# Modulation blocks and the gates of the matrix memory moved into the middle of projections and between the heads' steps

## The chip, the cores and the metric

The kernel runs on one core of one Trainium2 chip, in one launch, in float32. The metric is the device time of an execution in microseconds (us); lower is better. Engines go by these names: TensorE (PE) multiplies matrices, VectorE (DVE) and ScalarE (ACT) work on whole tiles, GpSimd (POOL) does additions, products and small transfers, SyncE (SP) issues the loads of the weights.

## The reference, cut to what matters

A transformer block of its own comes first (attention, an MLP with 4096 hidden columns, a gated addition of a per-layer embedding). Its 256 tokens of 1024 numbers then go, with 256 tokens of context, through a second model of two layers. Each of these layers is modulated by a vector c: a matrix of 1024 x 3072 makes a shift, a scale and a gate. The first of them is the one that the change touches: latent attention on one side, a matrix memory of four heads (mLSTM) in two directions on the other.

```python
def second_block(x, c, ctx, c_ctx, ...):
    h_lat, h_ctx = x, ctx
    for layer in range(DEPTH_2):
        w_mod, b_mod = mods[layer]
        shift_l, scale_l, gate_l = jnp.split(jax.nn.silu(c) @ w_mod + b_mod, 3, axis=-1)
        u_lat = rmsnorm_2(h_lat, norms[layer]) * (1 + scale_l[:, None]) + shift_l[:, None]
        ...
        h_lat = h_lat + gate_l[:, None] * y_lat
    return rmsnorm_2(h_lat, final_norm)

def combine(a, h, mo, z):      # end of the first layer's mixer
    hm = head_rmsnorm(merge_heads(h) * sigmoid(mo), norm)
    return (jnp.concatenate([merge_heads(a), hm], axis=-1) * jax.nn.silu(z)) @ w_out
```

Here a is the output of the latent attention, h that of the matrix memory, and mo and z are columns of the layer's projection u @ w_in (512 and 1024 of them; z00 is the half of z that belongs to a, z01 the half that belongs to h). The code of combine is given here by its formulas.

## The kernel before, in words

**Tiles.** Tokens lie in tiles of 128, two for the 256 tokens and four with the context. A large projection is computed as three products of split halves (HALVES: hi x hi, hi x lo, lo x hi), so that a tile of 128 tokens and 512 columns takes 24 matmuls over the eight steps of the inner dimension; te_project_steps, te_tm and te_fm issue them through the line numbered L500.

**Weights.** Every weight matrix is cut into chunks of 1 MB in the order of _chunks (L79). SyncE loads them one after another into landing slots (wraw), two of them once the first block is done. ScalarE then casts the high half (ac_split, L1033) and VectorE computes the remainder (ve_split, L1443) into one of two pairs of buffers. A slot is free for the next load when VectorE has computed the remainder of its chunk; a chunk that is used raw (the modulation weights "mod m", uq and ukv) frees its slot when TensorE has used it. _use_order (L156) says in which order the chunks are used; its table "ahead" puts a modulation block in front of a named chunk. From that _landings (L176) plans by program which load waits for what, and after which chunk's use each split follows (SPLITS_AFTER). Each engine's program then calls ac_after or ve_after at that place. A queue is in order: an engine that waits at one instruction does nothing that stands behind it.

**Modulation.** The weights of the modulation come in twelve blocks of 512 columns, 0 to 5 for the first layer, 6 to 11 for the second. For a block te_mods (L575) runs 2 x 32 small matmuls on the raw chunks, ve_mods copies the row (L1504), and po_mods writes it to DRAM in four small DMAs (L2037). Columns are read back and transposed (te_modulation_columns, L643, and ve_modulation_columns); the gate rows are loaded by po_load_gates (L2064, L2065) and spread by eight matmuls (te_modulation_gates, through the helper of L635), added in ve_modulation_gates. In the kernel before, blocks 4 to 7 stand in front of the norm of the second model's first layer (um0, in te_latents), block 8 behind the projections cq and ckv, block 9 behind mv, and blocks 10 and 11 behind z01.

**The matrix memory.** te_mlstm projects mq, mk and mv; VectorE applies a convolution to mq and mk. TensorE adds up the log forget gates (gb); VectorE makes rows of gates (ga), TensorE transposes them (ga_rows, L868), VectorE runs a maximum along the rows, and TensorE transposes that back (mrow). For each of four heads TensorE computes decays (two banks) and scores (four banks), ScalarE the weights by exponentials, VectorE the masks and the weighted scores (L1819), TensorE the values of four tiles (L622), and VectorE divides each by its denominator (L1829 to L1842). Behind all heads stand the projection mo with a Sigmoid on ScalarE, products on VectorE, the norm of the heads (L1863 to L1876, GpSimd L2179 to L2224), the projections z00 and z01 with a Silu on ScalarE (L1352), products on VectorE and GpSimd (ve_cat, po_cat), a turn of the product by transposes, and the output projection out00, out01. Sigmoid and Silu are not used between the heads' exponentials. The last layer's norm (um1) follows: GpSimd adds the gated product to the tokens (po_mix_in), then loads the gates, then takes the norm's factor (stats) and scales.

**Banks.** A matmul writes one of eight PSUM banks. Ring objects hand them out; a bank is taken again when the engine that read it has released it (K.empty).

Of the kernel before, what the change touches and what calls it, by code (L numbers as in the profile page):

```python
# [9 lines left out]
ALU = mybir.AluOpType  # L10
# [64 lines left out]
def _chunks():  # L75
# [43 lines left out]
    mods(4, 4)  # L119
    tm("ckv", "l0_w_in", eo[1], eo[3], ((eo[7], eo[8]),))  # L120
    mods(8, 1)
# [148 lines left out]
class Kit:  # L270


    def __init__(self, nc, ctx, ins, out):
# [44 lines left out]
        self.mod_ring, self.up_ring = Ring(2, 6, 3, 6, 3, 6, 3, 6, 3, 6, 3, 6), Ring(4, 5, 6, 7)  # L318
# [47 lines left out]
        self.selneg = self.arena[0:4, at:at + 4 * P]  # L366
        self.pads = [self.carve(4 * 512, 2, 384)[0], self.carve(4 * 512 + 768, 2, 384)[0]]
# [148 lines left out]
def te_tm(K, name, tiles, ready, n=512):  # L516

    for _ in te_tm_steps(K, name, tiles, ready, n=n):
        pass
# [244 lines left out]
def te_ple(K):  # L764
# [15 lines left out]
    for c in range(2):  # L780
        te_tm(K, f"pg{c}", range(2), lambda i: [K.turned(("h", i, 1))])
    for m in (4, 5):
        te_mods(K, m)


def te_latents(K):
    t = K.t
    te_modulation_columns(K, 0)
    for m in (6, 7):
        te_mods(K, m)  # L790
    te_norm_turn(K, "um0", 4, D)
    te_modulation_gates(K, 0, (0, 1))
# [3 lines left out]
    te_mods(K, 8)  # L796
# [33 lines left out]
def te_mlstm_front(K, h):  # L830

    t = K.t
    for d in range(2):
        u = te_bank(K, K.ml_dec.next(), ("dec", h, d))
        if h == 0 and d == 0:
            t.wait_ge(K.sem("selneg_in"), 16)
        te_products(K, u.ps, [(K.selneg[:, h * P:(h + 1) * P], K.xn[0:4, d, 0:512])]).then_inc(K.full[u.b], 1)
    for s_ in range(4):
        c0 = 0 if s_ < 2 else 256
        u = te_bank(K, K.ml_st.next(), ("st", h, s_), empties=0)  # L840
        if h and s_ == 0:
            t.wait_ge(K.sem("ml_weighted"), 8 * h)
        te_products(K, u.ps[:, c0:512], [(K.mkT[:, h, s_ * P:(s_ + 1) * P], K.mqT[:, h, c0:512])]).then_inc(K.full[u.b], 1)


def te_mlstm(K):
    t = K.t
    all_u = lambda _: []
    te_fm(K, "mq", range(4), all_u, 0, 512)
    te_fm(K, "mk", range(4), all_u, 0, 512)  # L850
    u = te_bank(K, K.gemm.next(), ("gb",))
    gbp = u.ps[:, 0:32].rearrange("p (t d h) -> p t d h", t=4, d=2)
    t.wait_ge(K.sem("log_forget"), 1)
    for i in range(4):
        for d in range(2):
            if d == 0:
                src = [(j, "ones") for j in range(i)] + [(i, "tri_u")]
            elif i < 2:
                src = [(i, "tri_l")] + [(j, "ones") for j in range(i + 1, 2)]
            else:  # L860
                src = [(0, "ones"), (1, "ones"), (i, "tri_l")] + [(j, "ones") for j in range(i + 1, 4)]
            m = te_products(K, gbp[:, i, d, :], [(K.sqc(n_), K.glog[:, j, d, :]) for j, n_ in src])
    m.then_inc(K.full[u.b], 1)
# [6 lines left out]
    te_tm(K, "mv", range(4), all_u)  # L870
    te_mods(K, 9)
# [11 lines left out]
    for h in range(ML_H):  # L883
        if h + 1 < ML_H:
            te_mlstm_front(K, h + 1)
# [11 lines left out]
def te_cat(K, layer, tiles, tile0):  # L897

    for c in range(2):
        te_tm(K, f"z{layer}{c}", tiles, lambda i: [])  # L900
# [1506 lines left out]
```

## Time and profile before

| | |
|---|---|
| time, median of 3 runs | 1244.55 us (1243.85 to 1245.34) |
| profiled execution, its own time | 1245.57 us |
| its span | 1244.2 us |
| mean granted clock of TensorE | 0.885 |
| TensorE busy | 1028.7 us, 83% |
| VectorE busy | 550.6 us, 44% |
| ScalarE busy | 433.3 us, 35% |
| GpSimd busy | 206.9 us, 17% |
| shares of the chain of waits | TensorE 72%, VectorE 7%, ScalarE 7%, DMA 6%, issue 4%, GpSimd 4% |
| moved by DMA | 134.09 MB, mean 108 GB/s |

The span runs from the first to the last instruction of one profiled execution; its own time adds what lies around that. A share is busy time over the span, so it mixes stretches with different limits. The chain of waits starts at the last instruction and goes back, at each step, to what released it, or to the instruction ahead of it on its engine; its pieces add up to the span. The granted clock of TensorE stands in tenths of full speed or as a mean; 1.00 is 2.4 GHz.

### The profile page before, as it was taken

To read this page: it belongs to the slowest core of one execution; us is meant where nothing else is said; L and a number is where in the kernel's file an instruction comes from. 1 tells how busy PE (TensorE), PEld (TensorE's weight loads), DVE (VectorE), ACT (ScalarE), POOL (GpSimd) and SP (SyncE) were. 2 spreads that over 40 slices of the span, in tenths; PEclk is the share of its full clock that TensorE was granted. 3 is DMA by queue.
4 is the path that set the end of the run, shared out by engine and by line. 5 is a ranking of instruction groups with operands and counts; after the bars stand their busy time and mean duration, and the time that the engine had idled before them with its cause. 6 is when DMAs were issued, how large, how long until landed. Compare 5 with 4: busy or idle time off the path is not lost.

```text
span 1244.2 us, 14755 instructions
## 1 busy us (share of the span) xinstructions
PE 1028.7 (83%) x6042; PEld 831.0 (67%) x6042; DVE 550.6 (44%) x855; ACT 433.3 (35%) x695; POOL 206.9 (17%) x244
## 2 busy tenths in 40 slices
PE   3998849999995758876999967699496897888986
PEld 3886638899984536743878734488375676666765
DVE  3556244444445414204536734634233433565643
ACT  4446324344443414324542131223123426321442
POOL 3500023011002332220000000013033000650001
PEclk9999878999996856888999867799788797999988
DMA  8631274565655380323002230012514022114040
GB/s 300 225 110 68 68 246 135 181 200 172 201 186 170 116 273 2 105 68 100 2 2 69 73 130 0 1 58 86 196 35 138 17 88 82 35 40 159 7 135 34
DMA packets 83782, 134.09 MB, mean 108 GB/s; under 512 B 4841, under 2 KB 42651, under 8 KB 83460
## 3 DMA queue, kind: packets, MB, share of 16 engines
q1 hardware_dynamic: 79520, 120.54, 29.6%
q0 software_dynamic: 3184, 8.08, 2.0%
q10 hardware_dynamic: 1012, 4.53, 1.1%
q8 instruction: 48, 0.79, 0.3%
q14 instruction: 18, 0.15, 0.0%
HBM read 132.04 MB, written 1.10 MB: 107 GB/s over the span
## 4 chain that ended last, share of the span: by engine, by line
PE 72%; DVE 7%; ACT 7%; DMA 6%; issue 4%; POOL 4%; POOLq 0%; ACTq 0%; DVEq 0%
PE banks L500 34%; PE banks L635 9%; PE banks L733 8%; PE banks L752 7%; PE banks L622 4%; PE banks L603 3%; DMA wraw<-in_l_w_mod 3%; ACT w_hi L1033 2%; PE banks L610 2%; DVE w_lo L1443 2%; PE banks L575 1%; PE banks L548 1%; POOL arena L2211 1%; ACT uT_hi L1070 1%; ACT probs L1051 1%
## 5 line engine op out<-in xcount | busy, mean ns | idle before, releaser
L1443 DVE TENSOR_TENSOR w_lo<-wraw,w_hi 128x2048 fp32r<-128x2048 f32 (+3 forms) x73 | 167.2, 2291 | 260.4 <-ACT w_hi L1033 260.4
L1033 ACT CAST w_hi<-wraw 128x2048 fp32r<-128x2048 f32 (+3 forms) x73 | 135.6, 1858 | 242.5 <-PE banks L500 196.2
L500 PE MATMUL banks<-w_hi,uT_hi 128*128 128x512 f32 (+2 forms) x464 | 183.6, 396 | 8.9 <-DVE w_lo L1443 5.8
L500 PE MATMUL banks<-w_lo,uT_hi 128*128 128x512 f32 (+2 forms) x464 | 181.0, 390 | 0.0
L500 PE MATMUL banks<-w_hi,uT_lo 128*128 128x512 f32 (+2 forms) x464 | 180.7, 389 | 0.0
L500 PEld LDWEIGHTS banks<-w_hi,uT_hi 128*128 128x128 f32 x464 | 90.7, 196 | 27.9 <-issue 11.4
L500 PE MATMUL banks<-uT_hi,w_hi 128*128 128x256 f32 (+1 forms) x264 | 94.1, 356 | 14.3 <-DVE arena L1942 7.0
L500 PEld LDWEIGHTS banks<-w_hi,uT_lo 128*128 128x128 f32 x464 | 90.2, 194 | 16.9
L500 PEld LDWEIGHTS banks<-w_lo,uT_hi 128*128 128x128 f32 x464 | 90.7, 195 | 15.9
L500 PE MATMUL banks<-uT_lo,w_hi 128*128 128x256 f32 (+1 forms) x264 | 90.2, 342 | 0.0
L500 PE MATMUL banks<-uT_hi,w_lo 128*128 128x256 f32 (+1 forms) x264 | 90.1, 341 | 0.0
L575 PE MATMUL banks<-wraw,csilu 128*32 128x128 f32 x672 | 35.3, 379 | 60.3 <-DMA wraw<-in_l_w_mod 58.9
L733 PE MATMUL banks<-uT_hi,w_hi 128*128 128x256 f32 x256 | 73.5, 287 | 3.8 <-DVE uT_lo L1456 3.8
L733 PE MATMUL banks<-uT_lo,w_hi 128*128 128x256 f32 x256 | 73.4, 287 | 0.0
L733 PE MATMUL banks<-uT_hi,w_lo 128*128 128x256 f32 x256 | 73.3, 286 | 0.0
L575 PEld LDWEIGHTS banks<-wraw,csilu 128*32 128x32 f32 x672 | 26.3, 151 | 68.3 <-DMA wraw<-in_l_w_mod 38.7
L500 PEld LDWEIGHTS banks<-uT_hi,w_hi 128*128 128x128 f32 x264 | 53.1, 201 | 25.1 <-issue 12.4
L1116 ACT ACTIVATE probs<-banks,stats 128x256 f32<-128x256 f32 (+1 forms) x80 | 44.8, 561 | 71.9 <-DVE stats L1523 41.3
L622 PE MATMUL banks<-arena,probsT 128*128 128x128 f32 x448 | 63.1, 277 | 0.0
L548 PE MATMUL banks<-sq,xn 128*128 128x128 f32 x132 | 30.0, 385 | 38.2 <-ACT xn L1060 30.7
L635 PE MATMUL banks<-arena 64*128 64x128 f32 (+4 forms) x360 | 52.3, 346 | 8.4 <-DVE arena L1922 5.9
L1443 DVE TENSOR_TENSOR w_lo<-H,w_hi 128x2048 fp32r<-128x2048 f32 x16 | 37.1, 2320 | 46.3 <-ACT w_hi L1033 46.3
(245 smaller groups left out, 1864.0 us busy)
## 6 DMA issues: line engine op xcount, KB each, us to landing
wraw<-in_l_w_in SPq DMA_DIRECT2D x26, 1024.0 KB, 5.2
wraw<-in_l_w_mod SPq DMA_DIRECT2D x21, 1024.0 KB, 5.2
wraw<-in_w_up SPq DMA_DIRECT2D x11, 1024.0 KB, 5.3
wraw<-in_w_down SPq DMA_DIRECT2D x11, 1024.0 KB, 5.1
wraw<-in_l_w_out SPq DMA_DIRECT2D x8, 1024.0 KB, 5.0
wraw<-in_w_in SPq DMA_DIRECT2D x6, 1024.0 KB, 7.5
H<-in_w_up SPq DMA_DIRECT2D x5, 1024.0 KB, 5.5
H<-in_w_down SPq DMA_DIRECT2D x5, 1024.0 KB, 5.0
```

The costliest lines, as they stand in the source:

```text
L500: m = t.matmul(u.ps[:, 0:n], l[x], r[y], start=(kc + k + j == 0), stop=(kc == kparts - 1 and k == kn - 1 and j == 2))
L548: m = t.transpose(u.ps[:, j * P:(j + 1) * P], src[:, (j0 + j) * P:(j0 + j + 1) * P], K.ident)
L575: mm = t.matmul(u.ps[32 * j:32 * j + 32, 0:P], K.csilu[:, 4 * kc + k, :], w[:, k, j * P:(j + 1) * P], start=(kc + k == 0), stop=(kc + k == 4))
L603: t.matmul(u.ps[:, 0:w], o.q(h, qt), o.k(h, w), start=True, stop=True).then_inc(K.full[u.b], 1)
L610: m = t.transpose(u.ps[:, j * P:(j + 1) * P], K.probs[:, at, j * P:(j + 1) * P], K.ident)
L622: m = t.matmul(out.ps[:, (h % 4) * P:(h % 4 + 1) * P], K.probsT[:, at, j * P:(j + 1) * P], o.val(h, j), start=(j == 0), stop=(j == nj - 1))
L635: m = K.t.matmul(o, l, r, start=(i == 0), stop=(i == len(terms) - 1))
L733: m = t.matmul(u.ps[:, f * S:(f + 1) * S], w[x][:, k, f * P:(f + 1) * P], K.uT[y][:, k, 0:S], start=(k + j == 0), stop=(k == KT - 1 and j ...
L752: m = t.matmul(u.ps, hid[x][:, k, i * P:(i + 1) * P], w[y][:, k, :], start=(c == 1 and k + j == 0), stop=(c == 8 and k == 3 and j == 2))
L1033: a.copy(K.halves(name)[0], K.raw(name)).then_inc(K.sem("weights_hi"), 1)
L1116: a.activation(K.probs[:, (base + n) % 4, 0:w], u.ps[:, 0:w], ACT.Exp, bias=mins[i], scale=-1.0, accum_out=sums[:, i:i + 1]).then_inc(K.em ...
L1443: v.tensor_tensor(lo, K.raw(name), hi.bitcast(F32), ALU.subtract).then_inc(K.sem("weights_lo"), 1)
```

## The change

Five things are changed; what is computed stays the same.

1. Blocks 4 to 11 of the modulation. Block 4 stands behind ckv, where block 8 stood; 5 in the middle of mq, 6 in the middle of mk, 7 in the middle of mv; 8 and 9 and 10 between the steps of the heads; 11 in the middle of z01. The first layer's columns are made between pg0 and pg1, its gates spread behind mv; the second layer's columns are made between out00 and out01.
2. The forget sums (gb) move into the middle of mq, the transposes ga_rows ahead of mk, and VectorE's running maxima between the convolutions of mk. mrow stands in the middle of mv and takes a bank of another ring.
3. z00 and mo are computed tile by tile, 24 matmuls and one bank for each tile, in 64 steps of three matmuls which te_fill puts between the heads' steps: 12 ahead of the first head, 14 behind the scores of each next head, one each between the values of tiles 1, 2 and 3. All eight tiles take bank 5; the scores, which had four banks, share three (the fourth tile of scores takes the free half of the third's bank).
4. Their sigmoids become exponentials: ScalarE computes exp(-x), GpSimd adds one, VectorE takes the reciprocal. For z00 VectorE multiplies a by the bank, GpSimd by the reciprocal (one buffer, zexp, for the four tiles); for mo VectorE takes four reciprocals (four buffers, moexp) and multiplies h behind the last head.
5. The heads' division takes five VectorE instructions for each tile instead of six. The squares, the factor and the scaling of um1 come earlier in ScalarE's and GpSimd's programs, ahead of out01.1's split and of the gate rows' load; the second layer's gates are spread behind gqk.1.

The diff, cut to its core:

```diff
     tm("cq", "l0_w_in", eo[0], eo[1])
-    mods(4, 4)
     tm("ckv", "l0_w_in", eo[1], eo[3], ((eo[7], eo[8]),))
-    mods(8, 1)
+    mods(4, 1)
...
     fm("mq", "l0_w_in", eo[3], eo[4])
+    mods(5, 1)
     fm("mk", "l0_w_in", eo[4], eo[5])
+    mods(6, 1)
     tm("mv", "l0_w_in", eo[5], eo[6])
+    mods(7, 1)
+    tm("z00", "l0_w_in", eo[8], eo[8] + 512)
+    mods(8, 2)
     tm("mo", "l0_w_in", eo[6], eo[7])
-    mods(9, 1)
-    for c in range(2):
-        tm(f"z0{c}", "l0_w_in", eo[8] + 512 * c, eo[8] + 512 * c + 512)
+    mods(10, 1)
+    tm("z01", "l0_w_in", eo[8] + 512, eo[9])
+    mods(11, 1)
     tm("out00", "l0_w_out", 0, 512)
-    mods(10, 2)
     tm("out01", "l0_w_out", 512, 1024)
...
-    ahead = {1: "up0.0", 2: "up0.0", 3: "ple", 4: "cq.0", 5: "cq.0", 6: "cq.0", 7: "cq.0", 9: "mo.0", 10: "out00.0", 11: "out00.0"}
+    ahead = {1: "up0.0", 2: "up0.0", 3: "ple", 5: "mq.1", 6: "mk.1", 7: "mv.1", 8: "z00.0", 9: "z00.0", 10: "mo.0", 11: "z01.1"}
...
+        self.zexp = self.rtmp[:, :, :].rearrange("p a b -> p (a b)")
+        self.moexp = [self.arena[:, at + (4 + 4 * i) * P:at + (8 + 4 * i) * P] for i in range(2)] + [self.presplit[:, i, :] for i in range(2)]
...
+def te_tile_steps(K, name, tiles, ring):
+    t = K.t
+    for it in tiles:
+        u = te_bank(K, ring.next(), (name, it))
+        for kc in range(2):
+            chunk = f"{name}.{kc}"
+            w = K.halves(chunk)
+            if it == tiles[0]:
+                t.wait_ge(K.sem("weights_lo"), SPLIT_NO[chunk] + 1)
+            for k in range(4):
+                l = [x[:, 4 * kc + k, it * P:(it + 1) * P] for x in K.uT]
+                for j, (x, y) in enumerate(HALVES):
+                    m = t.matmul(u.ps, l[x], w[y][:, k, :], start=(kc + k + j == 0), stop=(kc + k + j == 6))
...
+                yield
...
-    te_tm(K, "mv", range(4), all_u)
-    te_mods(K, 9)
-    u = te_bank(K, K.gemm.next(), ("mrow",))
+    te_fm(K, "mk", range(4), all_u, 0, 512, lambda: te_mods(K, 6))
+    mv = te_tm_steps(K, "mv", range(4), all_u)
+    te_fill(mv, 16)
+    te_mods(K, 7)
+    u = te_bank(K, K.turn.next(), ("mrow",))
...
+    te_fill(mv, 16)
+    te_modulation_gates(K, 0, (0, 1))
...
+    K.ml_dec, K.ml_st, K.ml_out = Ring(0, 1), Ring(2, 3, 4), Ring(6, 7)
+    side = itertools.chain(te_tile_steps(K, "z00", range(4), Ring(5)), te_tile_steps(K, "mo", range(4), Ring(5)))
+    t.wait_ge(K.sem("selneg_in"), 16)
+    te_mlstm_decays(K, 0)
     t.wait_ge(K.sem("silu_done"), 8)
-    te_mlstm_front(K, 0)
+    te_mlstm_scores(K, 0)
+    te_fill(side, 12)
+    te_mods(K, 8)
     for h in range(ML_H):
-        if h + 1 < ML_H:
-            te_mlstm_front(K, h + 1)
+        last = h + 1 == ML_H
+        if not last:
+            te_mlstm_decays(K, h + 1)
         for i in range(4):
...
+            te_mlstm_values(K, h, i)
+            if i in (1, 2):
+                te_fill(side, 1)
+        if not last:
+            te_mlstm_scores(K, h + 1)
+            if h != 1:
+                te_mods(K, 9 + h // 2)
+            te_fill(side, 14)
+    te_fill(side, 64)
...
+def ac_side(K, n):
+    if n < 4:
+        ac_exp_z(K, n)
+    else:
+        u = K.uses[("mo", n - 4)]
+        K.a.wait_ge(*K.stands(("mo", n - 4)))
+        K.a.activation(K.moexp[n - 4], u.ps, ACT.Exp, scale=-1.0).then_inc(K.empty[u.b], 1)
+    if n == 2:
+        ac_after(K, "z00.0")
+    if n == 3:
+        ac_after(K, "z00.1")
+    if n == 6:
+        ac_after(K, "mo.0")
+    if n == 7:
+        ac_after(K, "mo.1")
...
+    ac_mlstm_weights(K, 0, 0)
+    ac_exp_z(K, 0)
+    ac_mlstm_weights(K, 0, 1)
+    for h in range(ML_H - 1):
+        ac_mlstm_weights(K, h + 1, 0)
+        ac_side(K, 2 * h + 1)
+        ac_mlstm_weights(K, h + 1, 1)
+        if h != 1:
+            ac_mods(K, 9 + h // 2)
+        ac_side(K, 2 * h + 2)
+    ac_side(K, 7)
...
     for h in range(ML_H):
...
         if h + 1 < ML_H:
             ve_masked(K, h + 1)
+        if h < 2:
+            ve_over_z(K, 2 * h)
         for i in range(4):
...
+            ve_mlstm_head(K, h, i)
+        if h + 1 < ML_H:
+            ve_mlstm_weights(K, h + 1, 0)
+            if h != 1:
+                ve_mods(K, 9 + h // 2)
+            if h < 2:
+                ve_times_z(K, 2 * h + 1)
+            ve_mlstm_weights(K, h + 1, 1)
+            if h < 2:
+                ve_over_z(K, 2 * h + 1)
+            if h == 0:
+                ve_times_z(K, 2)
+                ve_after(K, "z00.0")
+            else:
+                ve_after(K, "z00.1" if h == 1 else "mo.0")
+    ve_after(K, "mo.1")
...
+def ve_times_z(K, i):
+    v, u = K.v, K.uses[("z00", i)]
+    v.wait_ge(K.sem("z_exp"), i + 1)
+    v.tensor_tensor(K.a_tm[:, i, :], K.a_tm[:, i, :], u.ps, ALU.mult).then_inc(K.empty[u.b], 1)
...
+def ve_over_z(K, i):
+    v = K.v
+    v.wait_ge(K.sem("z_opened"), i + 1)
+    v.reciprocal(K.zexp, K.zexp).then_inc(K.sem("z_open"), 1)
...
-    po_mods(K, 9)
+    po_mods(K, 6)
+    po_mods(K, 7)
+    for i in range(4):
+        po_open(K, ("z00", i), K.zexp, "z_opened")
+        g.wait_ge(K.sem("z_open"), i + 1)
+        g.wait_ge(*K.taken_out(("z00", i)))
+        g.tensor_tensor(K.a_tm[:, i, :], K.a_tm[:, i, :], K.zexp, ALU.mult).then_inc(K.sem("gated_first"), 1)
+        if i < 2:
+            po_mods(K, 8 + i)
+    for i in range(4):
+        po_open(K, ("mo", i), K.moexp[i], "mo_opened")
+        if i == 1:
+            po_mods(K, 10)
...
     po_mix_in(K, 0, range(4))
+    po_rstd(K, "um1", D)
+    po_scale(K, "um1", tiles, D)
     po_load_gates(K, 1)
```

## Rows read from the trace of the kernel before

Times are us from the span's start unless a heading says otherwise.

**Rows 1.** The chain of waits, 425 to 484: start us, us, what (x pieces).
```profile
430.06 7.10 DMA wraw<-in_l_w_mod
...
461.08 1.04 POOL stats L2019
...
475.77 7.12 PE banks L635 x8
```

**Rows 2.** ScalarE's timeline, 434 to 464: start us, us, line, operation.
```profile
438.13 1.06 ACT L1051 ACTIVATE probs<-H 128x1024 f32<-128x1024 f32 x1
```

**Rows 3.** The chain of waits, 600 to 1000.
```profile
635.65 0.86 PE banks L603 x2
...
639.61 2.69 PE banks L622 x24
...
643.03 43.80 PE banks L500 x192
...
696.35 23.34 PE banks L500 x96
...
732.30 8.20 PE banks L635 x10
...
758.29 0.67 DVE probs L1819
...
763.05 8.52 PE banks L635 x16
...
809.53 65.57 PE banks L500 x288
...
907.21 45.41 PE banks L500 x192
```

**Rows 4.** TensorE's timeline, 686 to 733; in brackets the idle time before, its releaser.
```profile
694.49 1.87 PE L868 MATMUL banks<-sq,ga_ 128*4 128x128 f32 x8 [1.64 <-DVE ga_ L1774]
...
719.61 1.08 PE L575 MATMUL banks<-wraw,csilu 128*32 128x128 f32 x32
...
729.43 1.93 PE L575 MATMUL banks<-wraw,csilu 128*32 128x128 f32 x32 [8.74 <-DMA wraw<-in_l_w_mod]
```

**Rows 5.** Windows: stretch, us, busy PE PEld DVE ACT POOL, clock, DMA, GB/s.
```profile
762.00:772.00 10.00, 8.95 (x22) 5.02 (x22) 2.84 (x8) 2.34 (x7) 0.00 (x0) 0.54 0.00 0
...
810.00:832.00 22.00, 22.00 (x98) 18.18 (x98) 4.28 (x4) 5.38 (x6) 1.04 (x1) 1.00 0.16 49
```

**Rows 6.** The chain of waits, 874 to 908.
```profile
879.87 5.22 DMA wraw<-in_l_w_mod
...
895.46 0.70 DVE presplit L1476
```

**Rows 7.** TensorE's timeline, 952 to 979.
```profile
962.09 1.94 PE L548 MATMUL banks<-sq,xn 128*128 128x128 f32 x8 [9.31 <-ACT xn L1060]
...
974.41 3.78 PE L635 MATMUL banks<-probsT,sel 2*128 2x512 f32 x4
```

**Rows 8.** ScalarE by line and form: busy us, mean ns | idle before.
```profile
L1033 ACT CAST w_hi<-wraw 128x2048 fp32r<-128x2048 f32 x68 | 129.2, 1901 | 216.0 <-PE banks L500 169.8 <-PE banks L752 30.3 <-DMA wraw<-in_w_up 7.8
...
L1352 ACT ACTIVATE probs<-banks 128x512 f32<-128x512 f32 x12 | 7.2, 598 | 17.4 <-PE banks L500 17.4
```

**Rows 9.** VectorE by line and form: busy us, mean ns | idle before.
```profile
L1443 DVE TENSOR_TENSOR w_lo<-wraw,w_hi 128x2048 fp32r<-128x2048 f32 x68 | 159.6, 2348 | 234.9 <-ACT w_hi L1033 234.9
...
L1840 DVE TENSOR_SCALAR arena<-banks,stats 128x128 f32<-128x128 f32 x16 | 5.6, 351 | 0.6
...
L1742 DVE TENSOR_TENSOR arena<-banks,sq 128x512 f32<-128x512 f32 x8 | 5.5, 688 | 4.8 <-PE banks L635 4.8
...
L1544 DVE RECIPROCAL stats<-stats 128x4 f32<-128x4 f32 x20 | 3.4, 170 | 0.1
...
L1837 DVE RECIPROCAL stats<-stats 128x2 f32<-128x2 f32 x16 | 2.7, 166 | 0.5
```

**Rows 10.** VectorE's timeline, 840 to 853.
```profile
841.24 1.52 DVE L1876 TENSOR_TENSOR arena<-arena,stats 128x512 f32<-128x512 f32 x1 [2.99 <-POOL stats L2224]
```

More of the change, by code:

```diff
@@ L513, in te_fill, with te_tm @@
         next(steps, None)
-def te_tm(K, name, tiles, ready, n=512):
-    for _ in te_tm_steps(K, name, tiles, ready, n=n):
+def te_tm(K, name, tiles, ready, n=512, between=None):
+    steps = te_tm_steps(K, name, tiles, ready, n=n)
+    if between:
+        te_fill(steps, 4 * len(tiles))
+        between()
+    for _ in steps:
         pass
@@ L1039, in ac_after, with ac_mods @@
         ac_split(K, p)
+def ac_mods(K, m):
+    for k in range(2):
+        ac_after(K, f"mod{m}.{k}")
 def ac_squares(K, name, srcs, width, ready, junk=None):
@@ L1341, in ac_cat @@
 def ac_cat(K, layer, tiles, tile0):
     a = K.a
-    for c in range(2):
+    for c in (0, 1) if layer else (1,):
         ac_after(K, f"z{layer}{c}.0")
+        if layer == 0:
+            ac_mods(K, 11)
         for i in tiles:
@@ L1359, in ac_cat @@
         ac_after(K, f"out{layer}{c}.0")
+        if layer == 0 and c:
+            ac_squares(K, "um1", [K.H[:, i, :] for i in range(4)], D, [[(K.sem("mixed_in"), 5 + i)] for i in range(4)])
         ac_after(K, f"out{layer}{c}.1")
@@ L1367, in ac_gla @@
     tiles = [K.H[:, i, :] for i in range(4)]
-    ac_squares(K, "um1", tiles, D, [[(K.sem("mixed_in"), 5 + i)] for i in range(4)])
     ac_norm_turn(K, "um1", tiles, D, K.uT, [i * P for i in range(4)], [K.freed["out01.1"]], modulated=True)
@@ L1504, in ve_mods @@
     v.tensor_copy(K.modrow[:, :], u.ps[:, 0:P]).then_inc(K.empty[u.b], 1)
+    for k in range(2):
+        ve_after(K, f"mod{m}.{k}")
 def ve_attention(K, names, results, during=None):
@@ new lines, in ve_mlstm_weights @@
+def ve_mlstm_weights(K, h, d):
+    v = K.v
+    for s_ in range(4):
+        wl = K.xn[:, s_ % 2, 512:1024]
+        u = K.uses[("st", h, s_)]
+        at = -256 if s_ == 3 else 0
+        v.wait_ge(K.sem("ml_weights"), 8 * h + 4 * d + s_ + 1)
+        if d == 0:
+            v.wait_ge(*K.stands(("st", h, s_)))
+        if h and s_ == 0:
+            v.wait_ge(*K.stands(("num", h - 1, 3)))
+        for c0, c1 in ML_RANGES[d][s_]:
+            m = v.scalar_tensor_tensor((K.probs, K.probsT)[d][:, s_, c0 * P:c1 * P], u.ps[:, c0 * P + at:c1 * P + at], ML_D ** -0.5,
+                                       wl[:, c0 * P:c1 * P], ALU.mult, ALU.mult)
+        m.then_inc(K.sem("ml_weighted"), 1)
@@ L1881, in ve_cat @@
     halves = (K.a_tm, K.h_tm) if layer == 0 else (K.g_out, K.na_out)
-    for c in range(2):
+    for c in (0, 1) if layer else (1,):
         ve_after(K, f"z{layer}{c}.0")
+        if layer == 0:
+            ve_mods(K, 11)
         for i in tiles:
@@ L2229, in po_cat @@
     halves = (K.a_tm, K.h_tm) if layer == 0 else (K.g_out, K.na_out)
-    for c in range(2):
+    for c in (0, 1) if layer else (1,):
         for i in tiles:
```

366 lines of the change are left out of this document (184 added, 182 removed).

## The prediction

> **What bounds the kernel now.** I read the chain of waits first, then TensorE's timeline with its gaps, the granted clock by windows, and last the prices by form. The chain shows TensorE as the usual end of a wait, with four exceptions, and the change touches all of them. At the start of the second block it runs through loads of the modulation weights, the copies of their rows to DRAM and GpSimd's load of the gate rows, until 475.77, then through eight gate matmuls of 7.12 us to 482.89 [rows 1]; the inputs of the norm had been squared long before, at 439.2 [rows 2]. Before the matrix memory TensorE stands 8.74 us for the second half of block 9 [rows 4]. Inside its heads, from 732.30 to 809.53, it is fed by ScalarE and VectorE in turn, one head's weights taking from 758.29 to 763.05 [rows 3], at a granted clock of 0.54 where the projection behind it has 1.00 [rows 5]. After z01 it waits again for halves of blocks 10 and 11 [rows 6]. So there is time to win in waits, and a second time in the clock.
>
> **The change, part by part.** Terms are differences at the same point of the work; minus is a gain.
>
> (1) Start of the second block. Blocks 4 to 7, their DRAM copies and the gate rows leave the queue in front of the norm; GpSimd's rstd, which starts at 461.08 behind them, no longer waits for them. What is late next is the last square, which ends at 439.19; with 0.5 for the hand-off rstd starts at 439.7, 21.4 earlier, and its own 1.04, a scaling as long as the square, 1.06, and the first transpose follow as before: first transpose near 442, -21.4. The column transpose moves between pg0 and pg1; its rows come from blocks 0 to 3, used in the first block, so it costs a few short TensorE passes, hidden in the wait for pg1's split. The gates leave too: -7.1 [rows 1, 2]. Block 4 takes block 8's old place, at no cost: same instructions, same cover (the norms of cq). Term: **-28.5**.
>
> (2) mq to the first decay, now 643.03 to 732.30, 89.3 us [rows 3]. Gone: block 9 with its wait, 1.08 + 8.74 + 1.93 = 11.7; the 1.6 us wait for ga [rows 4], since mq.1 now runs meanwhile; the slow start of mv behind it, 23.34 for 96 matmuls against a third of 65.57: 1.5 [rows 3]. Added: blocks 5, 6, 7 at 2 x 1.08 each, 6.5 [rows 4]; the gates, eight passes of 0.43 at full clock (the 512-column passes of 0.86 per pair), 3.4; 7.1 if the clock is low [rows 1, 3]. New waits: mv.0 may load only when mod6.0 is used, so VectorE, in order, reaches mv.0's remainder 5.2 + 1.9 + 2.3 = 9.4 us later [rows 6, 8, 9] and only then reads the second ga row. That frees the bank for mk.1's second tile, which TensorE wants after mod6.1 and one tile, 6.6 us: with the copy out of 0.7 and hand-offs +4.7 (by the same steps 1.1 less if the load is 4 us). mod7.1 loads behind mv.1's split, whose convolutions are late by the same: +1.9. [...] Sum -14.8 + 6.5 + 3.4 + 4.7 + 1.9 + 5.8 = **+7.5**.
>
> (3) The heads with z00 and mo. Now 77.2 to 809.53, plus 192 of the 288 matmuls of 65.57, 43.7: 120.9 [rows 3]. After, TensorE's work at full clock: per head, eight 512-column passes of 0.43, four of half that width and forty of 0.112 [rows 3] make 8.8, so 35.2; projections 43.7; blocks 8 to 10, 6.5; together 85.4. Then the waits. All side tiles share bank 5, so tile 1 of z00 (step 9) waits until tile 0 is multiplied out; VectorE does that behind the second direction's weights (2.7, half of 758.29 to 763.05 with hand-offs), which ScalarE starts only behind tile 0's exponential (0.6 [rows 8]): 0.6 + 0.5 + 2.8 + 0.8 = 4.7. Later tiles of z00 cost an exponential and a product each, 1.4, three times; tiles of mo an exponential, 0.7, three times: 6.3. In head 1 VectorE comes late from the split of mo.0 (1.9 + 2.3 after step 28), then masks 1.4 (two of 0.69), reciprocal 0.7 and the first tile, 2 x 0.35 plus three of 0.17 with hand-offs 1.4 [rows 8, 9]: 7.8 us, where TensorE needs the freed bank after 4.6: 3.2. The split of mo.1 stands, on ScalarE, ahead of direction 1's weights and, on VectorE, behind them and a reciprocal: 0.6 + 1.9 + 3.4 + 0.7 + 2.3 = 8.9 after step 32, while TensorE reaches step 37 after 4.1: 4.8. In head 3 the split of z01.0 does what mo.0's did: 2.7. Waits 21.7. Three falls of the clock: 6.9. Sum 114.0, term **-6.9**. The blocks' loads are covered: mod8 to mod10 are issued 9 us or more ahead. GpSimd issues four DMAs for each of them between its additions; I cost them at nothing, as the next tile is some 10 us off by the steps above (35.2 of heads for eight tiles and the blocks), and without that cover they would be part of the third rival.
>
> (4) Rest of mo's gating to the output projection, now 853.2 to 907.2: 54.0 [rows 3]. After: z01 21.9 with block 11 inside, 2.2, loaded 9 us before: 24.0. During it VectorE runs z01.1's split, four reciprocals, four products and the head norms, until 21.3 from the start (now covered by two projections, here by one). Only then comes out00.0's split, 2.3, which releases out00.1's load, 5.2, cast 1.9, remainder 2.3, and in front of these on both engines nothing of the transposes may start: 33.1. From the first copy to the first output matmul it takes 895.46 to 907.2, 11.7 [rows 3, 6]. 44.8: **-9.2**. The two loads of blocks 10 and 11 are gone; a new wait of 9 us on VectorE's queue takes their place.
>
> (5) Last norm. Squares come ahead of the last cast and GpSimd's rstd ahead of three DMA issues: the 9.31 us gap [rows 7] becomes product 0.7, GpSimd's addition, estimated at two of those, 1.3, square 1.1, cast 1.9 (in front of the scaling) and scaling 1.1, with 0.3 for hand-offs: 6.4, -2.9. The gate matmuls, 3.78 [rows 7], run behind gqk.1 at full clock, 1.8: -2.0. Term **-4.9**.
>
> Sum: -28.5 + 7.5 - 6.9 - 9.2 - 4.9 = -42.0. The profiled execution took 1245.57 (span 1244.2), so 1203.6; the median shown is 1.0 lower: **1202.6 us**.
>
> What no row shows: a reciprocal of 128x512. Rows have 0.166 for two elements and 0.170 for four [rows 9], 2 ns an element, so 1.2; one pass as a 128x512 product is 0.69. It can't be below nothing. I take 0.69, since a product of two elements also costs what the reciprocal costs; the upper end adds 0.5 x 8 = 4. The exponential I take as the 0.60 of the sigmoid and Silu [rows 8]. The Trainium skill, VectorE: DVE Perf Modes, "First, the fixed hardware budget", says that the reciprocal runs an iterative divide with a repeat count of 8. Read as eight passes per element, the sum would be 38 higher; the 4 ns between two and four elements speak against that reading.
>
> **Rivals.**
> - *Everything overlaps* (0.15). Nothing in the side work needs a result of its own head, and the clock stays at 1.00 if the side work keeps TensorE going, as it does in 810 to 832 [rows 5]. Then the 28.6 of waits and falls in the heads vanish: 1174. Against it stands the order of VectorE's queue, which (3) walks through.
> - *The heads hide nothing* (0.10). The tile waits chain up behind bank 5 and the heads take what they and the projections take now plus blocks 8 to 10, 120.9 + 6.5: +13.4, 1216.
> - *GpSimd and VectorE collide* (0.07). Twelve additions and products of 128x512 are new on GpSimd in a stretch where it was idle. One product of VectorE beside a GpSimd pass took 1.52 [rows 10] where 0.69 is usual; twelve times 0.83 on the path is +10, 1212.6. The Trainium skill, GPSIMD Engine Reference, "1. Specifications", says that GpSimd shares its SBUF interfaces with VectorE when that reads two SBUF inputs; the row agrees. Against it: most of VectorE's work in the heads has an input in PSUM.
> - *The reciprocal takes eight passes* (0.04). 8 x 0.69 = 5.5, so 4.8 more for each of four in the heads and four before the head norms, all on the path: +38, 1241, no change that counts.
> - *The blocks in the middle starve* (0.04, the other side). Only two landing slots are left and a block needs both, so each of blocks 5 to 11 could stand as block 9's second half does now: seven times 8.74 less the 1.9 counted, +59: 1262, slower. It decides from 42/7 = 6 us a block. Against it: by the loading order most halves are issued a tile or more ahead; only mod7.1 isn't. If the blocks were not in the middle at all, that would be the same time.
>
> **How the numbers follow.** 0.60 is left for the forecast. What a measurement can tell from no change is 0.2%, 2.5 us. The range takes in the forecast's unknowns: without the waits at step 9 and at mo.1 and the three falls it is 16.4 lower, and half of the overlap case belongs there, so 1184; at the upper end "nothing hidden" with the gates at low clock (+3.7) and two more falls (4.6), 1224. Left outside are the reciprocal, the starving blocks and the far half of the overlap: under 2 in 10. Faster by over 0.2%: 0.60 + 0.15 + 0.10 + 0.07, with a little of the reciprocal's spread, 0.93; within: 0.03; slower: 0.04.
>
> **What would show it.** Right: first transpose of the norm near 442, mq near 614, gap before mk.1's second tile about 4 us released by VectorE's copy of the ga row; a gap of 4 to 5 us at z00's second tile released by VectorE's product; one of about 5 us at mo's second half released by mo.1's remainder; the transposes before the output projection starting some 9 us after z01's end. Wrong: no gaps in the heads (then the overlap case), TensorE waiting on DMA in blocks 5, 6, 8 to 11 (starving), reciprocals of over 1.2 us, or products of VectorE at 1.5 us beside GpSimd. If mq doesn't start by 620, step (1) is wrong.

## The result, and the profile after

The changed kernel takes **1234.47 us** (median of 4 runs, 1232.38 to 1236.75) where the kernel before took 1244.2 in the same comparison: ratio **0.992, 95% interval 0.990 to 0.995**. The forecast was 1202.6, with a range of 1184 to 1224. The direction was right; of the 42 us a quarter came. The profiled execution has a span of 1231.4 us, 12.8 less than before, and the stages compare like this (the points are read from TensorE's timeline; the heads end with the last matmul of mo or z00, every other stage where the next begins):

| stage | before, us | after, us | difference | forecast term |
|---|---|---|---|---|
| start to mq's first matmul | 643.0 | 610.2 | -32.9 | -28.5 |
| mq to the first decay | 89.1 | 93.1 | +4.0 | +7.5 |
| heads, mo and z00 | 121.2 | 134.2 | +13.1 | -6.9 |
| to the output projection | 53.5 | 56.2 | +2.6 | -9.2 |
| to the end | 337.4 | 337.8 | +0.4 | -4.9 |

The first two stages together came out 7.9 us better than forecast. Of what is missing, 20.0 us lie in the third stage, 11.8 in the fourth and 5.3 in the fifth. For the third and the fourth, the chain of waits of the changed kernel shows what was waited for (start us, us, what):

```profile
610.15 11.14 PE banks L506 x48
...
703.28 8.07 PE banks L670 x12
...
730.45 3.26 DVE rtmp L2023
...
750.70 3.27 DVE rtmp L2023
...
765.30 3.26 DVE rtmp L2023
...
786.44 3.34 DVE rtmp L2023
...
842.26 6.47 DVE arena L1921 x2
848.74 6.43 DVE presplit L1921 x2
...
872.99 5.12 DMA wraw<-in_l_w_out
```

L2023 and L1921 are VectorE's reciprocals, for z00 and for mo. They fill 13.1 us of the chain in the heads and 12.9 behind mo; the kernel before has reciprocals of two and four elements only [rows 9]. VectorE's groups by line and form, from 700 to 880, have their price:

```profile
L2023 DVE RECIPROCAL rtmp<-rtmp 128x512 f32<-128x512 f32 x4 | 13.4, 3344 | 0.0
L1921 DVE RECIPROCAL arena<-arena 128x512 f32<-128x512 f32 x2 | 6.6, 3320 | 0.0
L1921 DVE RECIPROCAL presplit<-presplit 128x512 f32<-128x512 f32 x2 | 6.5, 3296 | 0.0
...
L2016 DVE TENSOR_TENSOR arena<-arena,banks 128x512 f32<-128x512 f32 x4 | 2.7, 685 | 5.3 <-ACT rtmp L1427 5.3
```

A reciprocal of 128x512 takes 3.3 us, 4.8 times the product of the same size in the last row; the forecast had taken it at the product's 0.69, because reciprocals of two and four elements cost no more than products of that size [rows 9]. TensorE's timeline has the waits of the heads (idle before and its releaser in brackets):

```profile
721.54 0.79 PE L549 MATMUL banks<-w_hi,uT_hi 128*128 128x512 f32 x1 [4.71 <-DVE arena L2016]
734.95 0.58 PE L670 MATMUL banks<-arena,probs 128*128 128x129 f32 x1 [3.01 <-DVE arena L2009]
...
756.77 0.50 PE L549 MATMUL banks<-w_hi,uT_hi 128*128 128x512 f32 x1 [2.98 <-DVE arena L2016]
769.81 1.66 PE L670 MATMUL banks<-arena,probs 128*128 128x129 f32 x6 [5.87 <-DVE arena L2009]
...
791.99 0.80 PE L549 MATMUL banks<-w_hi,uT_hi 128*128 128x512 f32 x1 [6.90 <-DVE w_lo L1552]
797.63 0.50 PE L549 MATMUL banks<-w_hi,uT_hi 128*128 128x512 f32 x1 [0.69 <-ACT arena L1411]
...
832.03 0.94 PE L670 MATMUL banks<-arena,probs 128*128 128x129 f32 x6 [3.57 <-DVE arena L2009]
```

The places are those that the forecast named (z00's second tile, head 1, mo's second half, head 3). Where a reciprocal stands in front, the wait is new (734.95) or 1.6 to 2.7 us longer than forecast (756.77, 769.81, 791.99). With two more waits of 1.41 and two of 0.69 the stage has 31.9 us of waits; the forecast had 21.7.

### The profile page after: what moved, and what is told of

Read it like the earlier page. It is cut to its first block, busy times and chain, and to the rows that moved or that the text cites. A ratio compares the mean times of both kernels' runs of the same rounds, so it can differ in the third digit from the quotient of the medians.

```text
span 1231.4 us, 14759 instructions
## 1 busy us (share of the span) xinstructions
PE 1011.6 (82%) x6042; PEld 824.0 (67%) x6042; DVE 575.2 (47%) x849; ACT 431.4 (35%) x694; POOL 222.4 (18%) x254
## 4 chain that ended last, share of the span: by engine, by line
PE 67%; DVE 11%; ACT 8%; issue 5%; POOL 4%; DMA 4%; ACTq 0%; POOLq 0%; DVEq 0%
PE banks L506 27%; PE banks L670 8%; PE banks L768 8%; PE banks L787 7%; PE banks L657 4%; PE banks L549 3%; PE banks L638 3%; ACT w_hi L1098 3%; PE banks L645 2%; DVE w_lo L1552 2%; PE banks L610 1%; DMA wraw<-in_l_w_mod 1%; DVE rtmp L2023 1%; POOL arena L2393 1%; DVE arena L1967 1%
## 5 line engine op out<-in xcount | busy, mean ns | idle before, releaser
L506 PE MATMUL banks<-w_hi,uT_hi 128*128 128x512 f32 (+2 forms) x400 | 158.6, 397 | 7.3 <-DVE w_lo L1552 5.8
L506 PE MATMUL banks<-w_lo,uT_hi 128*128 128x512 f32 (+2 forms) x400 | 155.9, 390 | 0.0
L506 PE MATMUL banks<-w_hi,uT_lo 128*128 128x512 f32 (+2 forms) x400 | 155.4, 389 | 0.0
L506 PEld LDWEIGHTS banks<-w_hi,uT_hi 128*128 128x128 f32 x400 | 78.3, 196 | 22.9 <-issue 9.2
L506 PEld LDWEIGHTS banks<-w_hi,uT_lo 128*128 128x128 f32 x400 | 78.0, 195 | 14.3
L506 PEld LDWEIGHTS banks<-w_lo,uT_hi 128*128 128x128 f32 x400 | 78.4, 196 | 13.3
L583 PEld LDWEIGHTS banks<-sq,xn 128*128 128x128 f32 x132 | 21.2, 194 | 57.7 <-issue 44.0
L657 PEld LDWEIGHTS banks<-arena,probsT 128*128 128x128 f32 x448 | 57.3, 195 | 0.2
L506 PEld LDWEIGHTS banks<-uT_hi,w_lo 128*128 128x128 f32 x264 | 53.9, 204 | 5.3
```

The source lines that it names most:

```text
L506: m = t.matmul(u.ps[:, 0:n], l[x], r[y], start=(kc + k + j == 0), stop=(kc == kparts - 1 and k == kn - 1 and j == 2))
L583: m = t.transpose(u.ps[:, j * P:(j + 1) * P], src[:, (j0 + j) * P:(j0 + j + 1) * P], K.ident)
L657: m = t.matmul(out.ps[:, (h % 4) * P:(h % 4 + 1) * P], K.probsT[:, at, j * P:(j + 1) * P], o.val(h, j), start=(j == 0), stop=(j == nj - 1))
```

## The experiments

All times are medians; ratios are to the kernel before, run on the same chip, with their 95% intervals.

**1. No reciprocals at all.** sigmoid(x) is (1 + tanh(x/2))/2, so ScalarE computes the hyperbolic tangent where it computed the exponential, GpSimd adds one as before, and VectorE only multiplies:

```diff
-    a.activation(K.zexp, K.uses[("z00", i)].ps, ACT.Exp, scale=-1.0)
+    a.activation(K.zexp, K.uses[("z00", i)].ps, ACT.Tanh, scale=0.5)
...
-    v.reciprocal(K.zexp, K.zexp).then_inc(K.sem("z_open"), 1)
...
-        v.reciprocal(K.moexp[i], K.moexp[i]).then_inc(*c.tick())
...
-        v.tensor_tensor(K.h_tm[:, i, :], K.h_tm[:, i, :], K.moexp[i], ALU.mult)
+        v.scalar_tensor_tensor(K.h_tm[:, i, :], K.h_tm[:, i, :], 0.5, K.moexp[i], ALU.mult, ALU.mult)
```

> Both sigmoids by the hyperbolic tangent, sigmoid(x) = (1 + tanh(x/2))/2: ScalarE computes tanh(x/2) where it computed exp(-x), GpSimd adds one as before, VectorE's eight reciprocals of 128x512 go and its products take the factor 0.5 along. Theory (the reciprocals, 3.3 us each, stand on the path): the four of z00 give back 12 to 13 us in the heads, the four of mo 12 to 13 between mo and the output projection, so 1209 us, ratio to the kernel before 0.972. Rival 1 (the waits come from the one bank of the side tiles and the order of VectorE's queue, and the reciprocals only fill them): under 5 us, 1230 or more. Rival 2 (GpSimd's passes collide with VectorE): no change beyond 3 us, since GpSimd's passes stay.

Measured: **1212.71 us, 0.975 (0.974 to 0.977)**, 21.8 faster than the change. The windows of its heads and of the stage behind them (stretch, us, busy PE PEld DVE ACT POOL, clock, DMA share, GB/s):

```profile
706.12:826.77 120.65, 99.61 (x594) 72.21 (x593) 51.52 (x136) 29.84 (x70) 21.76 (x23) 0.91 0.26 88
826.77:869.87 43.10, 31.30 (x193) 24.54 (x192) 26.09 (x30) 13.38 (x15) 16.57 (x19) 0.82 0.37 123
```

The same two windows of the changed kernel:

```profile
703.28:837.52 134.24, 102.31 (x593) 76.10 (x594) 64.34 (x140) 29.82 (x70) 23.50 (x23) 0.89 0.24 79
837.52:893.67 56.15, 31.73 (x192) 24.84 (x192) 40.25 (x34) 13.37 (x15) 16.14 (x19) 0.74 0.28 94
```

Heads -13.6, the stage behind them -13.0, a little more than the 12 to 13 of the theory. The whole gained less, 20.1 us from span to span: in this execution the stage from mq to the first decay is 2.4 longer (95.5 at a granted clock of 0.90, against 93.1 at 0.95) and the last stage 3.6 (341.4 against 337.8), both over instructions that the edit does not touch. GpSimd's passes stayed (21.8 us against 23.5), so the rival that put the loss on them falls. The Trainium skill, ScalarE: Activation LUTs, "Table sets: the hidden batching unit", lists tanh in the set of exp; the trace agrees: between 700 and 880 this kernel has one table load, in front of the Silu of z01, and so has the changed one.

**2. The tangent for mo alone** (the edits of mo from the diff above).

> The tangent for mo alone; z00 keeps its exponentials and its four reciprocals. Theory: the 13.1 us of VectorE's four reciprocals ahead of the head norms go, 1221 to 1222 us, and the heads stay as long as they are, 134 us from the first decay to mo's last tile. Rival (those four are hidden behind z01 on TensorE): within 3 us of 1234.

Measured: 1224.21 us, 0.984 (0.983 to 0.986). From mo's last tile to the output projection 43.2, heads 135.4: mo's four reciprocals cost 13 us there and nothing in the heads, and what is left between runs 1 and 2 is the four of z00.

**3. Four sizes of reciprocal.** Behind mo's reciprocals VectorE takes four more, on columns that nobody reads any more:

```diff
+    v.wait_ge(K.sem("gated_first"), 4)
+    for lo, n in ((0, 8), (8, 32), (40, 128), (168, 256)):
+        v.reciprocal(K.zexp[:, lo:lo + n], K.zexp[:, lo:lo + n]).then_inc(*c.tick())
```

> The changed kernel with four more reciprocals of VectorE behind those of mo, on 8, 32, 128 and 256 columns of the buffer zexp, whose content is no longer needed there; the result is the same. Theory (an element costs 6.2 ns, from 3.3 us for 512 and 0.170 us for 4, and under some 25 elements a fixed part hides it): about 0.17, 0.3, 0.9 and 1.7 us, 3.1 us in all on the path, 1237 us. Rival (the price per element is 2 ns, as between two and four elements, and the wide ones are slow for another reason, such as GpSimd beside them): 0.18, 0.23, 0.42 and 0.69 us, under 1.6 us in all.

One execution, 1233.39 us. VectorE's groups by form:

```profile
L1925 DVE RECIPROCAL rtmp<-rtmp 128x256 f32<-128x256 f32 x1 | 1.7, 1694 | 0.0
L1925 DVE RECIPROCAL rtmp<-rtmp 128x128 f32<-128x128 f32 x1 | 0.9, 893 | 0.0
L1925 DVE RECIPROCAL rtmp<-rtmp 128x32 f32<-128x32 f32 x1 | 0.3, 294 | 0.0
L1925 DVE RECIPROCAL rtmp<-rtmp 128x8 f32<-128x8 f32 x1 | 0.1, 144 | 0.0
```

From 128 to 256 elements it is 801 ns, from 32 to 128 599, from 8 to 32 150: 6.25 ns an element each time, and 0.09 us fixed. GpSimd is idle from 840.3 to 859.2 and the four stand between 855.6 and 858.4, so a pass of GpSimd beside them is not what makes a reciprocal slow. The price comes out as the theory said. The stage behind the heads is 58.9 us here, against 56.2 in the changed kernel, so the four, 3.0 together, stand on the path; in the time of a single execution that can't be told from the spread of executions.

**4. Block 11's row and out00.0's split ahead of the head norms**, reciprocals as in the change, and **5. the same with the tangent.**

```diff
         v.tensor_tensor(K.h_tm[:, i, :], K.h_tm[:, i, :], K.moexp[i], ALU.mult).then_inc(K.sem("h_gated"), 1)
+    ve_after(K, "z01.0")
+    ve_mods(K, 11)
...
-        ve_after(K, f"z{layer}{c}.0")
-        if layer == 0:
-            ve_mods(K, 11)
```

> Exponentials and reciprocals stay; in VectorE's program the copy of block 11's row and the split of out00.0 that follows it stand ahead of the head norms instead of behind them. Theory (the load of out00.1 waits for that split): the load is issued about 11 us earlier, but VectorE's last products of the gating then come last, so the transposes in front of the output projection start 5 us earlier, 1229 us. Rival (the head norms are the longer chain and get 2.6 us later by the split in front of them): 1235 to 1237.

> Both edits, the tangent for z00 and mo and block 11's row with out00.0's split ahead of the head norms. Theory: 25 us from the reciprocals and 3 more from the load, 1206 us. Rival (the two hide one another, since the load is issued early enough once the reciprocals are gone): the same as the tangent alone within 1 us.

Measured: 1233.71 us, 0.992 (0.990 to 0.994), and 1216.17, 0.977 (0.975 to 0.979). A miss, twice: 1229 and 1206 were expected; the fourth is level with the change (1234.47) and the fifth no faster than the tangent alone (1212.71). In the fourth the load of out00.1 does start early, 863.3 against 873.0, but the chain of waits now goes through the norms (start us, us, what):

```profile
861.07 2.20 DVE w_lo L1552
...
868.16 1.52 DVE arena L2045
...
875.14 4.47 DVE arena L2062 x2
```

The split stands in front of the norms, which go from VectorE to GpSimd and back twice, and delays them by its own length; out00.1's remainder then follows the last products. In the fifth VectorE even stands idle 5.93 us for out00.0's cast, since out00.0 may only be loaded once block 11 is used, and the norms begin at 849.1 where run 1 had them at 834.7; the stage behind the heads is 51.2 us, where run 1 had 43.1. The wait was real; moving the waiting instruction ahead was not the way to take it out.

**6. Block 11 between gqk.0 and gqk.1**, on the tangent, with its row, its DRAM copies and the second layer's gates behind it:

```diff
-    mods(11, 1)
     tm("out00", "l0_w_out", 0, 512)
...
     fm("gqk", "l1_w_in", 0, 512)
+    mods(11, 1)
...
-    ahead = {..., 10: "mo.0", 11: "z01.1"}
+    ahead = {..., 10: "mo.0", 11: "gqk.1"}
```

> On top of the tangent for both: block 11 stands between gqk.0 and gqk.1 and the second layer's gates behind gv, so that out00.0 is loaded into the slot that z01.0 leaves and not into the one that block 11 leaves. Theory (the chain block 11, load, cast, remainder, load, cast, remainder sets when the transposes start): the 7.2 us wait in front of them goes, 6 to 8 us from mo's last tile to the output projection, of which 1 to 2 come back in gqk: 1206 us. Rival (the head norms and the last products are as long): within 2 us of the tangent alone, 1211 to 1214.

Measured: **1203.66 us, 0.968 (0.966 to 0.970)**, 9.1 faster than the tangent alone. out00.0 now follows z01.0 into its slot. TensorE's timeline has one long wait among the transposes in run 1, and two shorter ones here, first run 1, then this run:

```profile
859.21 1.11 PE L583 MATMUL banks<-sq,arena 128*128 128x128 f32 x4 [7.20 <-DVE presplit L1585]
```

```profile
853.62 1.09 PE L583 MATMUL banks<-sq,arena 128*128 128x128 f32 x4 [2.89 <-DVE arena L2051]
856.94 1.11 PE L583 MATMUL banks<-sq,arena 128*128 128x128 f32 x4 [2.23 <-DVE presplit L1585]
```

From mo's last tile to the output projection it is 39.1 against 43.1, where the theory had 6 to 8: 2.1 us of waits, since they now end with VectorE's last products (the 2.89) and out00.1's remainder (the 2.23) and no longer with out00.1's load, and block 11's own matmuls, 1.95 us, which have only moved behind gqk.0. The rest of the gain lies behind the output projection, where this execution needs 335.6 and that of run 1 341.4. Runs 2 and 7 need 337.1 and 335.2 there without a late block 11, so that part is not shown to come from the move (more on this at the end).

**7. Four moves in VectorE's queue**, on the tangent, and **8. the same four moves alone**, with exponentials and reciprocals:

```diff
-    ve_mlstm_weights(K, 0, 1)
     ve_times_z(K, 0)
+    ve_mlstm_weights(K, 0, 1)
...
             ve_mlstm_head(K, h, i)
+            if i == 1 and h in (1, 3):
+                ve_after(K, "z00.0" if h == 1 else "mo.0")
...
+            if h == 1:
+                ve_after(K, "z00.1")
             ve_mlstm_weights(K, h + 1, 1)
...
-                ve_after(K, "z00.0")
-            else:
-                ve_after(K, "z00.1" if h == 1 else "mo.0")
```

> On top of the tangent for both: in VectorE's program the first product of z00 stands ahead of the second direction's weights of head 0, the split of mo.0 and of z01.0 between the second and third tile of heads 1 and 3, and the split of mo.1 ahead of the second direction's weights of head 2. Theory (the four waits of 4.7, 2.7, 3.7 and 3.6 us in the heads are places in VectorE's queue): each falls to under 1.5 us, 8 to 11 us in all, 1203 us. Rival (TensorE only waits at the next place, for weights or for the bank of the side tiles): less than 4 us, 1209 or more.

> The four moves in VectorE's queue alone, on the changed kernel: exponentials, GpSimd's additions and all eight reciprocals stay. Theory (queue order and reciprocals are two separate costs): the waits of 4.7 us at z00's second tile and 3.6 us in head 3 fall under 1.5, those in head 1 and at mo's second half lose the 2.3 us of the split and keep the reciprocal, 12 us and some clock, 1218 to 1222 us. Rival (the reciprocals take the place of what is moved, since VectorE has no idle time left in the heads): less than 5 us, 1230 or more.

Measured: **1194.59 us, 0.960 (0.958 to 0.962)**, and 1213.84, 0.975 (0.974 to 0.977). The windows of the heads, first the seventh, then the eighth:

```profile
707.20:810.48 103.28, 94.03 (x594) 68.01 (x593) 51.87 (x135) 29.84 (x70) 21.75 (x23) 0.96 0.28 94
```

```profile
706.81:819.60 112.79, 98.64 (x594) 71.95 (x593) 63.67 (x139) 29.87 (x70) 21.61 (x23) 0.92 0.26 86
```

So heads of 134.2 (change), 120.7 (no reciprocals), 112.8 (queue moved) and 103.3 (both): 13.6 and 21.4 alone, 31.0 together, 4 less than the sum. TensorE's timeline has what is left of the moved waits, first the seventh run (z00's second tile, mo's second half), then the eighth (head 1, mo's second half):

```profile
722.87 0.50 PE L549 MATMUL banks<-w_hi,uT_hi 128*128 128x512 f32 x1 [1.41 <-DVE arena L2011]
...
771.74 0.50 PE L549 MATMUL banks<-w_hi,uT_hi 128*128 128x512 f32 x1 [1.36 <-DVE w_lo L1552]
```

```profile
768.03 0.94 PE L670 MATMUL banks<-arena,probs 128*128 128x129 f32 x6 [1.38 <-DVE arena L2010]
...
780.89 0.50 PE L549 MATMUL banks<-w_hi,uT_hi 128*128 128x512 f32 x1 [0.38 <-DVE w_lo L1552]
```

In the seventh the four waits of run 1 (4.72, 2.65, 3.70, 3.58) are two of 1.41 and 1.36, and the other two are gone. Both gains are larger than expected. Against run 1 the seventh has 11.9 us less of waits in the heads, about the 8 to 11 expected, and 5.6 less of busy time for the same matmuls, at a granted clock of 0.96 and not 0.91. Against the change the eighth has 18.3 less of waits, where 12 were expected, and 3.7 less of busy time, at 0.92 and not 0.89: head 1's wait falls from 5.87 to 1.38 and that at mo's second half from 6.90 to 0.38, so their reciprocals are for the most part hidden once the splits are out of the way.

**9. z00 and mo back behind the heads**, with Silu and Sigmoid as in the kernel before; blocks, columns, gates, score banks and the shorter division stay as changed. **10. The same, with the split of mo.0 behind the last head's divisions** (`ve_mods(K, 10)` there copies the row only).

> The moved blocks, columns, gates, the three score banks and the five-instruction division stay; z00 and mo go back behind the heads as whole projections with Silu and Sigmoid, the products as in the kernel before. Theory (z00 and mo between the heads buy little, and their reciprocals cost all of it): first decay near 703 as in the changed kernel, heads 77 to 82 us, then 68 us for mo, z00, z01 with block 11, and about 20 us to the output projection, 1209 us, some 25 us faster than the change. Rival (the side tiles do fill the heads' waits, and without them the 6.5 us of blocks 8 to 10 and the long gaps come back): 1222 us or more.

> As the kernel with z00 and mo behind the heads, with one thing moved: VectorE splits mo.0 behind the divisions of the last head and not ahead of them. Theory (its 13.5 us wait in the last head is VectorE standing at the two splits of mo): 10 to 12 us faster, 1196 us, so level with the best kernel that has z00 and mo between the heads and block 11 in z01. Rival (mo's halves are loaded too late behind block 10, and TensorE waits for them instead): 1203 or more.

Measured: **1207.6 us, 0.972 (0.970 to 0.974)**, and **1194.62, 0.960 (0.959 to 0.962)**. TensorE's timeline in the last head, the ninth and then the tenth:

```profile
772.81 1.66 PE L669 MATMUL banks<-arena,probs 128*128 128x129 f32 x6 [13.54 <-DVE arena L1991]
```

```profile
767.40 0.63 PE L505 MATMUL banks<-w_hi,uT_hi 128*128 128x512 f32 x1 [3.61 <-DVE w_lo L1548]
```

All of the change except z00 and mo between the heads (blocks, columns, gates, banks, division and the last norm together) is worth 36 us, and z00 and mo between the heads as they were written lose 27 of them. Level with run 10 is run 7: with no reciprocals and with the four moves in VectorE's queue, side tiles between the heads break even with the same projections behind the heads. That they gain more than that is not shown. Whether run 10 would gain from a late block 11 as run 7 does was not tried.

**11. The second layer's gates back ahead of gqk**, on the tangent:

```diff
     te_norm_turn(K, "um1", 4, D)
+    te_modulation_gates(K, 1, (1,))
...
-    te_modulation_gates(K, 1, (1,))
```

> On top of the tangent for both: the second layer's gate matmuls go back ahead of gqk. Theory (at that place they cover TensorE's wait of 3.3 us for the last remainder of the transposes, which came up when they left): 1.5 to 2 us faster than the tangent alone, 1211 us. Rival (the gate rows' load now stands behind the norm's scaling on GpSimd and arrives late there): no gain, or up to 2 us slower.

Measured: 1206.85 us, 0.970 (0.969 to 0.972), 5.9 faster than the tangent alone. From the output projection to gqk it takes 69.3 us with the gates in front and 69.1 without, so they are hidden there, as expected; the 2.0 us that they took behind gqk.1 are gone. The rest of the 5.9 was not traced to an instruction; from the output projection to the end this execution takes 334.9, that of run 1 341.4 (more on this at the end).

**12. Tangent, queue and late block 11 together.**

> The tangent for both, the four moves in VectorE's queue, and block 11 between gqk.0 and gqk.1. Theory (the three act at different places): 1194.6 less the 7 to 8 us that the late block 11 gave on the tangent alone, 1187 us, ratio 0.954. Rival (with the heads shorter the loads of out00 become the limit again): 1191 or more.

Measured: **1183.96 us, 0.951 (0.950 to 0.953)**, 61 us faster than the kernel before and 50 faster than the change. Heads 102.6, stage behind them 39.1: the three act at different places. Of the 10.6 us between its median and run 7's, 4.0 lie in the stage behind the heads, as in run 6; the rest was not traced.

## Why the prediction was wrong, step by step

**Step (1) held.** The norm's first transpose starts at 440.28, forecast near 442; mq at 610.2, forecast 614. Of the 4.4 us beyond the term, the first block ends 1.6 earlier in this execution, and the two projections in front of the attention run 1.1 faster; the other 1.7 were not traced. The gate rows, the copies and the norm's late start are gone as it said.

**Step (2) held in its waits.** TensorE's timeline of the changed kernel:

```profile
666.06 0.50 PE L506 MATMUL banks<-uT_hi,w_hi 128*128 128x512 f32 x1 [4.74 <-DVE arena L1961]
...
686.85 1.08 PE L610 MATMUL banks<-wraw,csilu 128*32 128x128 f32 x32 [1.53 <-DMA wraw<-in_l_w_mod]
```

Forecast were 4.7, released by VectorE's copy of the gate row, and 1.9 for the half of block 7. The term came out 3.5 lower. No run shows the 5.8 for falls of the clock in it. What the runs show is that the same program took 93.1 us from mq to the first decay at a granted clock of 0.95 (the change) and 95.5 at 0.90 (run 1).

**Step (3) and step (4) failed at one place: "What no row shows".** The sentence was "I take 0.69, since a product of two elements also costs what the reciprocal costs; the upper end adds 0.5 x 8 = 4." The true price is 3.3, an excess of 2.6 for each of eight, 21 us. Without any reciprocal (run 1) the heads are 13.6 shorter and the stage behind them 13.0; the forecast had given its own reciprocals 1.4 and 2.8 of that, so 12.2 and 10.2 were missed. Run 2 shows that the two parts are separate. Without reciprocals the heads are 0.5 shorter than before and the stage behind them 10.4; by the forecast's sums, its own reciprocals taken out, it would have been 8.3 and 12.0. "Reciprocals of over 1.2 us" stood among the signs of being wrong, and the upper end had only half a microsecond for each. The rows did show why that was too little: a reciprocal of two elements costs 166 ns, about what another instruction of that size costs (157 at L2002 of the changed kernel), so the 4 ns between two elements and four are no price of an element. Run 3 has that price, 6.25 ns, from 8 elements up.

What is left of step (3), 7.8 us, is for the most part TensorE's own work: forecast 85.4 at full clock and 6.9 for three falls, 92.3 together, where run 1 has 99.6 busy at a granted clock of 0.91. No run shows the 6.9 as such. Both runs begin the heads at 0.50 (1.2 GHz); behind that, run 1 has three stretches at 0.50, behind the waits of 4.72, 3.70 and 3.58, and run 7, without these waits, has 1.00 from 716 to 810 and 94.0 busy. So waits and falls that went together were worth 5.6 us of busy time, and the matmuls were counted too short, by 4.9 (94.0 x 0.96 against 85.4) to 8.6 us. The waits were nearly right: 4.7, 2.7, 3.7 and 3.6 us in run 1, where the forecast had 4.7, 3.2, 4.8 and 2.7, with a reciprocal of 0.7 in the second and the third. And the clock of 0.54 that was read for the heads before is that of ten us [rows 5]; the whole of them, 732.3 to 809.5, has 0.75.

**Step (5) failed on a cover.** The gap was forecast to fall from 9.31 to 6.4 and fell to 6.23. But the gate matmuls had stood in a wait that the forecast didn't name. With them gone it is open, in TensorE's timeline of the changed kernel:

```profile
946.39 1.94 PE L583 MATMUL banks<-sq,xn 128*128 128x128 f32 x8 [6.23 <-ACT xn L1131]
...
962.60 0.55 PE L506 MATMUL banks<-uT_hi,w_hi 128*128 128x256 f32 x1 [3.33 <-DVE uT_lo L1565]
...
981.29 1.98 PE L670 MATMUL banks<-probsT,sel 2*128 2x512 f32 x4
```

3.33 us for the last remainder of the transposes, and 1.98 for the gates at their new place: the 3.78 at the old place [rows 7] had cost only what went beyond that wait. So the gates' move cost 1.5 us where 2.0 were to be won, 3.5 of the 5.3 that this term missed; the other 1.8 were not traced. Run 11 bears the cover out: with the gates in front, TensorE reaches gqk 0.2 us later.

**The rivals.** The mechanism that came true had a chance of 0.04: the reciprocal that takes several passes. Its price was too high, 5.5 for eight passes where 3.3 was measured; the Trainium skill, VectorE: DVE Perf Modes, "First, the fixed hardware budget", has a repeat count of 8 and no price, and the measurement decides: 3.3 us against 0.685 of a product of the same size, 4.8 times. With 2.6 in place of 4.8 for each, that rival's working gives 1202.6 + 21 = 1224, the upper end of the range; the count of TensorE's work in (3), 7.3 us, and the miss in (5), 5.3, put the time outside, though the first two stages gave 7.9 back. "Everything overlaps" did not come: the heads have 31.9 us of waits. "The heads hide nothing" has the right size for the heads, +13.4 against +13.1, by another cause, which is luck: without reciprocals and with the queue moved the heads, mo and z00 take 103.3, 17.9 less than before. The collision of GpSimd and VectorE shows in one pass (GpSimd's product at 789.87, beside VectorE's split, takes 3.19 us where the three others take 1.26), but VectorE's products of z00 stayed at 0.685. The blocks didn't starve: one wait of 1.53.

## What to carry to other kernels

An operation that stands in the trace only on a few elements has no price per element there: bound it from above by many passes of the nearest wide row, give that bound a real chance, and ask first whether the operation can be left out (here a tangent from the same table did). Where independent work is put between the steps of a chain, what decides is the order of the engine that serves both: every split or division that stands ahead of the chain's next small step can become a wait (runs 7 and 8). Before a piece of work is moved away, look at what it was covering.

## What the runs showed of the hardware

VectorE's reciprocal takes 3.3 us for 512 elements of a row, and between 8 and 512 elements 0.09 us and 6.25 ns for each. Two and four elements take 166 and 170 ns [rows 9], more than the 144 of eight in run 3; why, no run shows.

Executions of kernels with the same program in a stage differ there by some 4 us and more: from the output projection to the end run 1 took 341.4, run 2 337.1, run 7 335.2. Between 120 and 160 us behind the start of the output projection the granted clock is 0.79 in run 1 and 0.87 in runs 2 and 7, for the same instructions. Each kernel has one trace, so it stays open whether this goes with the kernel or with the execution; run 7's four executions alone lie between 1189.94 and 1195.10. A difference of 4 us between two single executions therefore says nothing here; the stages above are compared where they differ by more, or by waits that a row names.
